# Unread identity products on TensorE in front of five waits of a hybrid decoder step

**Trace summary.** One profiled execution on the slowest core, in us unless ns is written; L12 is line 12 of the kernel. 1 busy time (PEld: TensorE's weight loads), 2 busy tenths in 40 slices (PEclk: granted clock), 3 DMA queues, 4 the chain that ended last, 5 costly groups with the idle time before them and its releaser, 6 DMA issues.

```text
span 1090.8 us, 20592 instructions
## 1 busy us (share of the span) xinstructions
PE 1039.9 (95%) x8381; PEld 988.3 (91%) x8381; DVE 647.5 (59%) x1323; ACT 479.3 (44%) x884; POOL 253.7 (23%) x131
## 2 busy tenths in 40 slices
PE   5999999999999999988999989999999899999997
PEld 4899999998999976655899989999999899999997
DVE  5897886104432237763486799889889861110643
ACT  5456322345233167865423455545555641222322
POOL 3432422332000001031434500000000044445350
PEclk8999999999999899999999989999999989999998
DMA  9544273866339006247724123333333323233302
GB/s 232 132 112 99 78 236 91 258 197 228 103 69 109 1 1 217 103 136 220 213 82 133 41 57 96 98 98 97 97 109 99 104 68 88 87 93 92 108 9 82
DMA packets 164585, 124.75 MB, mean 114 GB/s; under 512 B 21187, under 2 KB 153771, under 8 KB 162700
## 3 DMA queue, kind: packets, MB, share of 16 engines
q1 hardware_dynamic: 160828, 106.63, 35.7%
q0 software_dynamic: 3456, 16.78, 4.5%
q10 hardware_dynamic: 208, 0.03, 0.0%
HBM read 109.66 MB, written 15.69 MB: 115 GB/s over the span
## 4 chain that ended last, share of the span: by engine, by line
PE 85%; DVE 6%; ACT 4%; issue 2%; DMA 2%; SPq 2%; POOL 0%; ACTq 0%; DVEq 0%
PE pair L2113 12%; PE pair L2115 12%; PE pair L2114 12%; PE pair L2296 10%; PE pair L2298 10%; PE pair L2297 10%; PE pair L2120 3%; PE pair L2466 2%; DVE arena L1424 1%; PE pair L2443 1%; PE pair L2453 1%; DMA ring<-in_w_in 1%; PE pair L2291 1%; DVE arena_r L1424 1%; SPq L693 1%
## 5 line engine op out<-in xcount | busy, mean ns | idle before, releaser
L858 POOL TENSOR_TENSOR ring_r<-ring,ring_r 128x1024 fp32r<-128x1024 f32 (+2 forms) x79 | 189.9, 2406 | 545.5 <-ACT ring_r L972 522.2
L2113 PE MATMUL pair<-arena_r,ring_r 128*128 128x272 f32 (+1 forms) x976 | 285.6, 293 | 8.7 <-POOL ring_r L858 4.9
L2115 PE MATMUL pair<-arena_r,ring_r 128*128 128x272 f32 (+1 forms) x976 | 283.2, 290 | 0.0
L2113 PEld LDWEIGHTS pair<-arena_r,ring_r 128*128 128x128 f32 (+1 forms) x976 | 183.2, 188 | 9.8 <-issue 7.4
L2115 PEld LDWEIGHTS pair<-arena_r,ring_r 128*128 128x128 f32 (+1 forms) x976 | 183.0, 188 | 0.4
L2114 PE MATMUL pair<-uT_r,ring_r 128*128 128x272 f32 (+1 forms) x592 | 170.3, 288 | 0.0
L2114 PE MATMUL pair<-arena_r,ring_r 128*128 128x272 f32 x480 | 139.1, 290 | 0.0
L972 ACT ACTIVATE ring_r<-ring 128x1024 fp32r<-128x1024 f32 (+2 forms) x79 | 80.7, 1024 | 103.0 <-PE pair L2115 80.3
L2114 PEld LDWEIGHTS pair<-uT_r,ring_r 128*128 128x128 f32 (+1 forms) x592 | 110.2, 186 | 0.6
L1424 DVE TENSOR_TENSOR arena<-arena 128x256 f32<-128x256 f32 (+6 forms) x150 | 93.7, 647 | 2.6
L2296 PE MATMUL pair<-arena_r 128*128 128x256 f32 (+2 forms) x324 | 95.1, 294 | 0.0
(11 more groups left out here) (385 smaller groups left out, 2394.0 us busy)
## 6 DMA issues: line engine op xcount, KB each, us to landing
ring<-in_w_in SPq DMA_DIRECT2D x26, 512.0 KB, 4.4
ring<-in_w_ffn_gate SPq DMA_DIRECT2D x21, 512.0 KB, 3.9
ring<-in_w_ffn_up SPq DMA_DIRECT2D x21, 512.0 KB, 3.9
ring<-in_w_ffn_down SPq DMA_DIRECT2D x16, 512.0 KB, 4.2
gate_spill<-arena SPq DMA_DIRECT2D x16, 272.0 KB, 4.7
ring<-in_w_o SPq DMA_DIRECT2D x8, 512.0 KB, 4.1
ring<-in_w_ple_gate SPq DMA_DIRECT2D x8, 512.0 KB, 4.1
arena<-gate_spill SPq DMA_DIRECT2D x2, 1904.0 KB, 11.8
```

Source lines behind the costliest of these rows:

```text
L858: eng.tensor_tensor(ring_r[:, n % RING, 0:slab_size(n)], ring[:, n % RING, 0:slab_size(n)], hi, ALU.subtract).then_inc(S["slab_split"], 1)
L2113: eng.matmul(out, w_hi, x_hi(k)[:, cols], start=n == 0, stop=False)
L2115: ins = eng.matmul(out, w_lo, x_hi(k)[:, cols], start=False, stop=n == len(steps) - 1)
```

**Starting point.**

| what | value |
|---|---|
| device time, median of 3 (lowest, highest) | 1093.23 us (1093.11, 1094.71) |
| profiled execution: its time, its span | 1092.62 us, 1090.8 us |
| mean granted TensorE clock | 0.978 |
| TensorE busy with products | 1039.9 us, 95% of the span |
| VectorE, ScalarE, GpSimd busy | 647.5, 479.3, 253.7 us |
| share of TensorE in the chain that ended last | 85% |

**Task.**

```python
def layer_front(h, lw):
    z = rmsnorm(h, lw['attn_norm']) @ lw['w_in']          # 1024 -> q, six k/v, gates, ssm input, merge gates
    ...
# per request group: three attention branches (compressed, selected, window) and a diagonal state-space branch
def layer_back(h, outs, ng, so, mg, p_l, lw):
    o_c, o_s, o_w = outs
    o = ng[..., 0:1] * o_c + ng[..., 1:2] * o_s + ng[..., 2:3] * o_w
    a = o.reshape(b, t, ATT_WIDTH) @ lw['w_att_br']
    s = so @ lw['w_ssm_br']
    h = h + (mg[:, :, 0] * a + mg[:, :, 1] * s) @ lw['w_o']
    f = rmsnorm(h, lw['ffn_norm'])
    h = h + (jax.nn.silu(f @ lw['w_ffn_gate']) * (f @ lw['w_ffn_up'])) @ lw['w_ffn_down']
    g = jax.nn.sigmoid(rmsnorm(h, lw['ple_norm']) @ lw['w_ple_gate'])
    return h + g * (p_l @ lw['w_ple'])
```

**Patch.** A helper issues n products of the 128x128 identity with itself into a PSUM bank that nothing reads before it is written anew. It is called at five places, each time ahead of a wait of TensorE that is there already. Three of the calls have a wait of their own, so that the bank is free (or the work before is taken).

```diff
+            def keep_clock(b, n):
+                for _ in range(n):
+                    eng.matmul(bank(b)[:, 0:P], ident, ident, start=True, stop=True)
+
             bias_line_part(0)
             bias_line_part(1)
             eng.wait_ge(*x_copied(9))
+            keep_clock(0, 5)
...
+            eng.wait_ge(S["s_taken"], 64)
+            keep_clock(0, 6)
             eng.wait_ge(S["qb_ready"], 2)
             eng.wait_ge(S["pt_copied"], 64)
             eng.wait_ge(S["o_taken"], 4)
...
             importance(1)
             turn_blocks(0)
             turn_keys(6)
+            eng.wait_ge(S["ss_taken"], 2)
+            keep_clock(0, 7)
             turn_keys(7)
             turn_windows(1)
             key_scores(1)
...
             for n, (i, c) in enumerate(product_list):
+                if (i, c) == (5, 0):
+                    eng.wait_ge(*out_of(("wo", 5)))
+                    keep_clock(norm_banks[0], 14)
                 product(i, c)
...
+            eng.wait_ge(*past("root_done", 1))
+            keep_clock(norm_banks[0], 20)
             eng.wait_ge(S["mid_new"], FC - 1)
             for c in range(KC):
```

**Outcome.** The kernel needs nearly the same time, 0.24% less.

| | before | after |
|---|---|---|
| device time, median (lowest, highest) | 1094.24 us (1092.66, 1094.71), 11 runs | 1090.86 us (1088.82, 1095.73), 11 runs |
| ratio of the two | | 0.9976, 95% interval 0.9965 to 0.9987 |
| profiled execution: its time, its span | 1092.62, 1090.8 us | 1088.83, 1087.0 us |
| mean granted TensorE clock | 0.978 | 0.989 |

The account below looks back on a forecast made before the run. The prediction took TensorE's granted clock behind its waits to bound the kernel where the change acts. Gains of 1.3, 0.4, 0.5, 1.3 and 1.9 us sum to 5.4 us, giving 1087.9 us, range 1084.5 to 1091.8.

Parts of the forecast that it names:

- The sum of 5.4 us: Whole kernel: gains of 1.3 at the head, 0.4 and 0.5 in attention, 1.3 and 1.9 at the FFN's start and end.
- That identity products hold the clock and that none overruns its wait: All five places: added products keep TensorE at full clock, and each group, 1.1 to 4.4 us, is shorter than its wait.
- the 0.22 estimated: All five groups: one identity product takes 0.22 us at full clock, estimated from five like products in 1.28 us.
- The FFN's start: Behind the wait at the FFN's start: 1.3 of a possible 2.4 us saved, as the second product waits for VectorE.
- The FFN's end: Behind the wait at the FFN's end: 4.15 us become about 2.2, saving 1.9 us, if no wait follows.
- The head: At the kernel's head: up to 2.1 us removable, 1.3 us counted because the clock is low over the whole stretch.
- the head's wait of 2.48 us is there and stays as it is: At the head: TensorE's idle 2.48 us ends when another engine delivers, and the change leaves it as it is.
- a gain at the head is a gain at the end: From the head onward: the 1.3 us saved there counts in full in the kernel's time.
- The sample's attention: Two groups in the sample's attention, where ScalarE's copies pace the transposes: gains of 0.4 and 0.5 us.
- a clock held at one wait leaves the others as they were: Whole kernel: unstated assumption that the five gains simply add, with the clock elsewhere unchanged; it underlies the 5.4 us.

**Why the prediction was half right.**

The main cause of the measured gain is the two groups at the FFN's ends. With these alone the kernel took 0.9982 of the time before, and the whole change 0.9981 on the same chip (each to within 0.0016). Between the same two products of the FFN the time went from 240.06 to 238.37 us, and from the first down product to the turning of p from 135.11 to 134.36 us: 2.44 us together, beside 2.6 us by the ratio on the first chip and 2.1 on the second. There are eight traces, of these kernels and of variants with other groups of identity products. The waits at the FFN's ends, 3.3 and 4.9 us, were followed by half clock in both traces that had no identity products in them, and in the six with them the clock never fell ahead of the first product behind the wait. The sum of 5.4 us came out twice too large since three of its terms failed: the head's, the attention's and that of the FFN's end.

*That identity products hold the clock and that none overruns its wait.* This was right at four of the five places: the clock was 1.00, no wait was overrun, and a product took 0.23 to 0.27 us beside the 0.22 estimated (of the ten records behind that estimate, 1.49 us, its row shows nine). At the head it failed: in two traces of four the clock fell all the same and a product took 0.49 us, and in another there was no wait and the group only cost time, as told below.

*The FFN's start, 1.3 us forecast.* 1.69 us came. As forecast, the second product still waited for VectorE, 1.84 us instead of 0.52, and the gain came behind it. In two of five further traces of kernels with these products the clock fell behind this second wait, which left 0.8 us of it.

*The FFN's end, 1.9 us forecast, "all on the path if no wait follows".* A wait followed, and 0.75 us were left: the clock itself gave back 1.86 us, as forecast, up to that wait, and 1.11 of them were lost there (counted by the products' starts; the idle time in the records is 0.86). Timelines of ScalarE, VectorE and GpSimd in the kernel before, and then in the changed one:

```profile
882.22 1.06 ACT L972 ACTIVATE ring_r<-ring 128x1024 fp32r<-128x1024 f32 x1 [2.24 <-PE pair L2115]
...
878.47 5.53 DVE L1424 TENSOR_TENSOR arena_r<-arena,zT_r 128x544 fp32r<-128x544 f32 x6
...
880.06 2.09 POOL L858 TENSOR_TENSOR ring_r<-ring,ring_r 128x768 fp32r<-128x768 f32 x1 [2.79 <-ACT ring_r L972]
883.36 2.88 POOL L858 TENSOR_TENSOR ring_r<-ring,ring_r 128x1024 fp32r<-128x1024 f32 x1 [1.21 <-ACT ring_r L972]
```

```profile
877.32 1.06 ACT L972 ACTIVATE ring_r<-ring 128x1024 fp32r<-128x1024 f32 x1 [0.37 <-PE pair L2115]
...
875.44 7.74 DVE L1424 TENSOR_TENSOR arena_r<-arena,zT_r 128x544 fp32r<-128x544 f32 x6
...
877.02 4.93 POOL L858 TENSOR_TENSOR ring_r<-ring,ring_r 128x768 fp32r<-128x768 f32 x2 [2.79 <-ACT ring_r L972]
```

At full clock TensorE is through with its first slab 6.3 us after the first down product and not 8.2. ScalarE's copy, which waits for that, comes earlier, and GpSimd's next subtraction follows the one before without a pause (two in 4.93 us). VectorE's six splits beside them took 7.74 us instead of 5.53, and TensorE waited 0.86 us for the last of VectorE's splits, which stood beside a third subtraction. That GpSimd stretches VectorE is read from the single records: a split takes 0.71 us, but each of the seven that began during a subtraction, in the 15 us behind the first down product of either kernel, ended 0.58 to 0.59 us after the subtraction's end. The Trainium skill, on the page "SBUF — State Buffer", section "SBUF: two separate sides", says that GpSimd and some operations of VectorE (those in a two-port mode, and those with two inputs in SBUF while GpSimd reads SBUF) share one port pair as an exclusive lock, so that the later of the two stands still until the other's instruction ends. The traces agree: besides these splits, which have two inputs, an operation of VectorE that takes 0.17 us alone lasted 1.62 us at the head, to the end of GpSimd's memset within 0.02 us (whether it ran in a two-port mode no row shows).

*The head, 1.3 us forecast.* With the head's products alone the kernel took 1.0002 of the time before (0.9992 to 1.0013). Two steps failed. The first is that the head's wait of 2.48 us is there and stays as it is. In four of the eight traces TensorE came to the head at half the pace (ten records ahead of it took 2.64 us and not 1.49) and had nothing to wait for. Three of these kernels had no identity products at the head, and the first product behind it started 5.37 to 5.38 us after those ten records began, as it did with the wait. In the fourth, which had them, it started after 7.41 us. So the five products cost 2.0 us there, and in the other three traces that had them the way from these ten records to the C maps (the state-space work that follows) was 1.5 to 1.9 us shorter than in the kernel before. The C maps were turned 1.95 us earlier in the change than before (0.46 of that from an earlier start). But over all eight traces they were turned at 37.68 to 40.04 us with the head's products, and at 37.99 to 39.73 without.

The second step that failed is that a gain at the head is a gain at the end. By the first block maps (the next part of the state-space work) nothing was left, 73.06 us beside 72.98. One wait of TensorE, the one that ends near 42 us, gave it back in two ways. In all seven traces without identity products in it, the wait ends 3.5 to 3.6 us after one small operation of VectorE. That takes 0.17 us behind GpSimd's memset, but in the four traces in which it began during the memset it lasted 0.46 to 1.62 us, to the memset's end within 0.04 us. In the changed kernel this cost 0.5 us in one trace and 1.15 in the other, and then a stretch at half clock behind the wait cost 1.4 to 1.5 us in both. With the head's products alone it was waiting only, 3.42 us instead of 1.72.

*The sample's attention, 0.9 us forecast.* Its two groups gained 1.6 us where they stand, more than forecast. But then the clock fell behind the next wait without a group, 2.1 us ahead of the branch projections: from the block scores to the FFN the change took 151.27 us, and the kernel before 151.34. With nine more identity products in that wait it took 149.75 us, and the kernel, without the head's products, 0.9962 of before (0.9947 to 0.9978) instead of 0.998. So the failed step is the silent one under every term of the sum: that a clock held at one wait leaves the others as they were. In all three traces that had at least one of the attention's waits pass without a fall, and none of the nine products, it fell at 526 us; in both where both waits fell, it did not. Five traces do not tell a link from chance, and by their times alone the kernels with and without the attention's products do not differ, so why the clock fell at 526 us stays open; that the fall there cost the 1.5 us is shown by the filled wait.

The profiled execution of the change was 3.8 us shorter than that of before, more than the medians say. 1.4 us of this lie between the block maps and the sample's block scores, where nothing was changed: the clock had fallen at 369 us before, and at 417 us, for a shorter time, after. A second trace of the same changed program had the fall at 369 us and none at 417.

**What to carry to other kernels.**

Work that only keeps TensorE busy paid here in the two long waits at the FFN's ends (3.3 and 4.9 us), behind which the clock fell in both traces without it. In the short waits of the sample's attention its gain showed only in the traces in which the next wait down the path was filled as well. Before a wait is filled, see in more than one trace that it is there: the one at the head was not, in half of them. And before a shorter stretch is counted as gain, look at what the engine next meets when it is early: here a memset, a slab's subtraction and an unfilled wait took back about half.

**What the runs showed of the hardware that was not expected.**

The length of a wait does not say whether the clock falls. Behind the wait of 1.57 us ahead of the block scores it was low in all four traces without identity products; behind one of 3.42 us, at 42 us with the head's products alone, it stayed at 1.00; and near 370 us it fell in five of the eight traces while TensorE was busy with small products all the time (clock 0.62 over 9.00 us of 9.00 us busy).

The same program falls in different places. The Trainium skill, on the page "TensorE: Matmul & The Clock Gate", section "What's actually happening", says that the same kernel shows different numbers of slow products from run to run, by where it starts against the gate. The traces agree: two traces of the changed kernel differ at 369 and 417 us. In each of the seven traces without identity products in the wait near 417 us the clock fell either near 370 us or there, never at both, whatever else was filled, and the stretch from the block maps to the block scores, the same work in all eight kernels but for nine identity products in one, took 407.8 to 410.9 us. The spread of the times, 1091.05 to 1096.37 us in 31 runs of the kernel before and 1088.22 to 1097.09 us in 12 of the change, is wider than the gain of 2.6 us, so one execution of each tells nothing here.
